# Attention probabilities: the normalisation moves from products with ones on TensorE to GpSimd

**Profile.** How to read it: one execution, slowest core, us unless ns; L and a number is a source line. 1 busy time by engine, 2 the same in 40 slices (tenths; PEclk the granted TensorE clock), 3 DMA queues, 4 the chain that set the end, 5 groups by cost and what they waited for, 6 DMA issues and landing times.

```text
span 2795.9 us, 51223 instructions; the slowest of 8 cores (2787.7 to 2795.9 us)
## 1 busy us (share of the span) xinstructions
PE 2713.3 (97%) x18404; PEld 1732.4 (62%) x18404; DVE 1449.8 (52%) x3209; ACT 932.0 (33%) x1984; POOL 516.5 (18%) x774
## 2 busy tenths in 40 slices
PE   5999999999999999999999999999999999999996
PEld 2655665666666666666665656766666666666663
DVE  0266448655355535543563565476544553554456
ACT  1476127332033103310354663173311330331136
POOL 1131036100000000000063301261000001000026
PEclk9999999999999999999999999999999999999998
DMA  9622723444433343334429425434444435444532
GB/s 133 135 47 47 201 46 61 91 71 77 79 65 72 58 84 69 65 59 83 74 36 221 83 51 156 92 61 91 74 93 89 83 62 91 76 73 74 90 70 118
DMA packets 81827, 237.72 MB, mean 85 GB/s; under 512 B 11386, under 2 KB 25986, under 8 KB 81026
## 3 DMA queue, kind: packets, MB, share of 16 engines
q0 software_dynamic: 63200, 191.02, 39.2%
q1 hardware_dynamic: 18370, 43.33, 4.7%
HBM read 407.56 MB, written 20.19 MB: 153 GB/s over the span
## 4 chain that ended last, share of the span: by engine, by line
PE 92%; ACT 2%; issue 2%; DVE 2%; DMA 2%; POOL 0%; ACTq 0%; DVEq 0%; POOLq 0%
PE ps L757 57%; PE ps L814 22%; PE ps L793 4%; PE ps L802 4%; PE ps L772 1%; DMA X<-xg 1%; PE ps L851 1%; PE ps L926 1%; PE ps L876 1%; PE ps L832 1%; DMA slab<-w_in 1%; PE ps L882 0%; ACT xT L1055 0%; ACT X L1048 0%; ACT xT L1062 0%
## 5 line engine op out<-in xcount | busy, mean ns | idle before, releaser
L757 PE MATMUL ps<-X,slab 128*128 128x386 bf16 (+6 forms) x10944 | 1692.2, 316 | 43.5 <-DMA slab<-w_in 21.7
L757 PEld LDWEIGHTS ps<-X,slab 128*128 128x128 bf16 x10944 | 1059.3, 97 | 660.5 <-issue 81.5
L814 PE MATMUL ps<-H,slab 128*128 128x384 bf16 (+2 forms) x4224 | 647.4, 313 | 0.0
L993 ACT ACTIVATE scr<-ps,fcw_s 128x384 f32<-128x384 f32 (+2 forms) x528 | 292.4, 555 | 1028.9 <-PE ps L757 1027.3
L814 PEld LDWEIGHTS ps<-H,slab 128*128 128x128 bf16 x4224 | 411.3, 97 | 223.1 <-issue 0.7
L1270 DVE SCALAR_TENSOR_TENSOR scr<-ps,fcw_s,scr 128x384 f32<-128x384 f32 (+2 forms) x528 | 307.9, 583 | 358.4 <-ACT scr L993 355.2
L1273 DVE SCALAR_TENSOR_TENSOR scr<-ps,fcw_s,scr 128x384 f32<-128x384 f32 (+2 forms) x528 | 308.8, 585 | 56.1 <-DVE scr L1270 1.4
L1406 POOL DMA_DIRECT2D slab<-w_up x88 | 47.4, 538 | 919.7 <-PE ps L757 683.7
L1280 DVE TENSOR_TENSOR H<-scr 128x384 bf16<-128x384 f32 (+2 forms) x264 | 142.4, 539 | 98.7 <-ACT scr L1011 69.2
L1021 ACT ACTIVATE scr<-xT 128x384 bf16<-128x384 f32 (+2 forms) x192 | 94.2, 498 | 210.8 <-DVE xT L1227 88.5
L1452 POOL TENSOR_TENSOR H<-H,xT 128x384 f32<-128x384 f32 (+2 forms) x168 | 147.0, 875 | 35.2 <-DVE xT L1248 9.2
(11 more groups left out here) (173 smaller groups left out, 1494.9 us busy)
## 6 DMA issues: line engine op xcount, KB each, us to landing
slab<-w_up POOLq DMA_DIRECT2D x176, 512.0 KB, 7.0
slab<-w_dn POOLq DMA_DIRECT2D x96, 384.0 KB, 5.9
slab<-w_in POOLq DMA_DIRECT2D x56, 512.0 KB, 9.4
slab<-w_o POOLq DMA_DIRECT2D x32, 512.0 KB, 8.1
xT<-xr SPq DMA_DIRECT2D x16, 563.0 KB, 18.8
slab<-w_dl POOLq DMA_DIRECT2D x16, 512.0 KB, 6.9
xT<-spill SPq DMA_DIRECT2D x16, 499.0 KB, 14.8
xT<-gtab SPq DMA_DIRECT2D x4, 1024.0 KB, 14.0
```

What stands on the lines that cost most here:

```text
L757: mm = e.matmul(PSB[s.bank][:, 0:n], lhsT=core.weights(s.slab, k, s.mcol * 128, 128), rhs=core.X(k, s.lo, s.hi), start=(k == 0), stop=(k = ...
L814: mm = e.matmul(PSB[s.bank][:, 0:n], lhsT=core.weights(s.slab, i, s.mcol * 128, 128), rhs=core.H(c, s.lo, s.hi), start=(i == 0), stop=(i = ...
L993: e.activation(out=M.scr[s.buf][:, 0:m], in_=PSB[s.bank][:, 0:m], func=AF.Copy, scale=core.fcw(l, PR0[s.b] + s.j + s.t * NPAIR, 0)).then_i ...
```

**Starting point.**

- time, median of 3 runs: 2795.04 us (lowest 2794.16)
- the profiled execution: time, span: 2797.53 us, 2795.9 us on its slowest core
- spans of the 8 cores: 2787.7 to 2795.9 us
- busy: TensorE matmul, VectorE, ScalarE, GpSimd: 2713.3, 1449.8, 932.0, 516.5 us
- share of TensorE in the chain that ended last: 92%

**Task.**

```python
def _sink_attend(q, k, v, dist, valid, bias_by_dist, sinks):
    s = jnp.einsum('...qhgd,...khd->...hgqk', q, k).astype(jnp.float32) * ATTN_SCALE
    bias = bias_by_dist[jnp.clip(dist, 0, WINDOW - 1)]            # (Q, K, H)
    ...
    s = jnp.where(valid, s + bias, NEG_INF)
    sink = sinks.astype(jnp.float32).reshape(KV_HEADS, GROUP, 1, 1)
    m = jnp.maximum(jnp.max(s, -1, keepdims=True), sink)
    p = jnp.exp(s - m)
    p = (p / (jnp.sum(p, -1, keepdims=True) + jnp.exp(sink - m))).astype(v.dtype)
    return jnp.einsum('...hgqk,...khd->...qhgd', p, v)

def _layer(x, ...):
    z = x @ w_in                                                     # (B, L, IN_W)
    q, k, v, gb, gc, h, pin = jnp.split(z, idx, -1)
    a = _swa_prompt(q, k, v, bias_by_dist, sinks)     # blocks of 128 queries against 256 keys
    c = gb * _dwconv3(u_ext, conv_w)                  # u_ext: gc * h, and the rows before it
    pm = _pool_mix(p_ext, pos0, pool_w, pool_scale)   # trailing means over 2, 4, 8, 16 positions
    mix = jnp.concatenate([a, c, pm], -1) @ w_o
    x = _ln(DEEPNORM_ALPHA * x + mix, ln1_g, ln1_b)
    ...                                               # the gated ConvFFN, and a second _ln
```

**Patch.** The sum of a row of exponents is now written by the exponent's own instruction on ScalarE (the sink in column 0 is part of the row), in place over the scores. VectorE takes the reciprocals of four sums at a time, and GpSimd multiplies the four heads of a half unit by them, 128x1024 in one instruction, and writes the probabilities in bf16. The transposes wait for that. The products with ones, the logarithm and the second exponential are gone; what the value products leave in bank 7 is copied out by ScalarE instead of multiplied by VectorE. The scores of the next unit wait for GpSimd, as it now reads their buffer, and VectorE writes the sink column again for each half unit. The first transposes of a unit and the copy out come one side step later than before. Dense tiles keep four banks during attention.

```diff
--- before.py
+++ after.py
@@ -108,7 +108,8 @@
 
 
 
-ONES = "tile att sums aev aatt aln vev vatt vln gwin gv0 gln".split()
+
+ONES = "tile att sums aev aatt aln vev vatt vln gwin gv0 gln gatt".split()
 SIXTEENS = ("ident sk skd prat dtab kcT veff vrow pw cw psc stc stp lnp fcw stf spill oconv opool oks offno").split()
 FAMILIES = dict(slab0=NSLOT, slab1=NSLOT, xp=len(XPIECES), xt=NCH, g=2, okp=2, ovp=2, offnt=2, oy=NOUT)
 Counts = collections.namedtuple("Counts", ONES + SIXTEENS + list(FAMILIES))
@@ -285,30 +286,32 @@
             bank_free[6] = (K.aatt if ab else K.vatt, ("cp", l, u, ab))
 
         def pv(u):
-            step("pv", l=l, u=u, arg=units[u], free=(bank_free.get(7), bank_free.get(3)))
-            bank_free[7] = (K.vatt, ("o", l, u))
-            bank_free[3] = (K.aatt, ("ln", l, u))
+            step("pv", l=l, u=u, arg=units[u], free=bank_free.get(7))
+            bank_free[7] = (K.aatt, ("o", l, u))
+
+        def recip(u, hf):
+            step("recip", l=l, u=u, j=hf, arg=units[u])
 
         def pv_out(u):
             step("pv_out", l=l, u=u, arg=units[u])
 
         for u in range(nu + 2):
+            if 1 <= u <= nu:
+                recip(u - 1, 1)
             if u < nu:
-                gp = units[u][0]
-                if u == 0 or units[u - 1][0] != gp:
-                    step("sink", l=l, u=u, t=gp)
                 scores(u, 0)
                 yield
-            if 1 <= u <= nu:
-                transp(u - 1, 0)
             if u >= 2:
                 pv(u - 2)
             yield
             if u < nu:
+                recip(u, 0)
                 scores(u, 1)
+            if 1 <= u <= nu:
+                transp(u - 1, 0)
+            yield
             if u >= 2:
                 pv_out(u - 2)
-            yield
             if 1 <= u <= nu:
                 transp(u - 1, 1)
                 yield
@@ -527,7 +530,6 @@
                 buf_free[buf] = (K.ovp[b - LB + 1], l)
             tick()
         release()
-        ctr["ring"] = 3
         step("vrow", l=l)
         side.append(attention(l))
         nun = 2 * len(range(R0, NP, 128)) * 4 + 14
@@ -847,7 +849,7 @@
                 for j in range(4):
                     i = (j // 2) * 4 + (j % 2) * 2 + s.j
                     o = (ch * 4 + j) * 128
-                    w.wait_ge(K.aatt, ("e", l, s.u, i))
+                    w.wait_ge(K.gatt, ("p", l, s.u, j // 2))
                     mm = e.transpose(out=tb[0:kk, o:o + nq], in_=O.P[0:nq, s.u % 2, i, ch * 128:ch * 128 + kk],
                                      identity=M.ident_b[0:nq, 0:nq])
             mm.then_inc(*K.att.did(("t", l, s.u, s.j)))
@@ -857,31 +859,23 @@
             w.wait_ge(K.vev, ("one", l))
             w.wait_ge(K.aev, ("v", l, blk))
             w.wait_ge(K.gv0, ("v", l, blk - 1)) if half or blk > 2 else w.wait_ge(K.vev, ("pad", l))
-            for ab in range(2):
-                kv = 2 * gp + ab
-                if ab == 0:
-                    w.wait_ge(K.vatt, ("cp", l, s.u, 0))
-                else:
-                    w.wait_ge(K.aatt, ("cp", l, s.u, 1))
-                for ch in range(2):
-                    kk = 128 if ch == 0 else nq
-                    b = blk - 1 + ch
-                    vt = O.V0 if ch == 0 else O.V
+            if s.free is not None:
+                w.wait_ge(*s.free)
+            w.wait_ge(K.vatt, ("cp", l, s.u, 0))
+            w.wait_ge(K.aatt, ("cp", l, s.u, 1))
+            for ch in range(2):
+                kk = 128 if ch == 0 else nq
+                b = blk - 1 + ch
+                vt = O.V0 if ch == 0 else O.V
+                for ab in range(2):
+                    kv = 2 * gp + ab
                     if nq == 128:
                         rhs = O.PT[0:kk, s.u % 2, ab, ch].rearrange("p j q -> p (j q)")
                     else:
                         rhs = O.PT[0:kk, s.u % 2, ab, ch, :, 0:nq]
-                    if ab == 0 and ch == 0 and s.free[0] is not None:
-                        w.wait_ge(*s.free[0])
                     mm = e.matmul(PSB[7][ab * 64:ab * 64 + 64, 0:4 * nq], lhsT=vt[0:kk, b, kv * 64:kv * 64 + 64], rhs=rhs,
                                   start=(ch == 0), stop=(ch == 1))
-                    if ab == 1 and ch == 1:
-                        mm.then_inc(*K.att.did(("pv", l, s.u)))
-                    if ab == 0 and ch == 0 and s.free[1] is not None:
-                        w.wait_ge(*s.free[1])
-                    mm = e.matmul(PSB[3][ab * 64:ab * 64 + 64, 0:4 * nq], lhsT=O.onerow[0:kk, 0:64], rhs=rhs,
-                                  start=(ch == 0), stop=(ch == 1))
-            mm.then_inc(*K.att.did(("den", l, s.u)))
+            mm.then_inc(*K.att.did(("pv", l, s.u)))
         elif s.kind == "d1":
             w.wait_ge(K.vev, ("kc", l))
             for gp in range(2):
@@ -936,7 +930,7 @@
 def scalar_program(e, w, core, steps):
     K, M, O, half = core.K, core.M, core.O, core.half
     PSB = M.PSB
-    NP, NT, H0 = core.geo.NP, core.geo.NT, core.geo.H
+    NP, NT, BASE = core.geo.NP, core.geo.NT, core.geo.BASE
     tb = PSB[6][:, :].bitcast(BF16)
     for s in steps:
         l = s.l
@@ -1052,8 +1046,9 @@
             nk = 128 + nq
             for i in range(s.j * 4, s.j * 4 + 4):
                 w.wait_ge(K.vatt, ("s", l, s.u, i))
-                e.activation(out=O.P[0:nq, s.u % 2, i, 0:nk], in_=O.S[0:nq, i, 0:nk], func=AF.Exp, scale=-1.0,
-                             bias=M.small[0:nq, 8 * (s.u % 2) + i:8 * (s.u % 2) + i + 1]).then_inc(*K.aatt.did(("e", l, s.u, i)))
+                c = 8 * (s.u % 2) + i
+                e.activation(out=O.S[0:nq, i, 0:nk], in_=O.S[0:nq, i, 0:nk], func=AF.Exp, scale=-1.0, bias=M.small[0:nq, c:c + 1],
+                             accum_out=M.small[0:nq, 16 + c:17 + c]).then_inc(*K.aatt.did(("e", l, s.u, i)))
         elif s.kind == "transp":
             gp, q0, nq = s.arg
             if s.j == 1:
@@ -1066,15 +1061,11 @@
                     e.activation(out=O.PT[:, s.u % 2, 1, 0, :, 0:nq], in_=t4[:, 0, :, 0:nq], func=AF.Copy)
                     e.activation(out=O.PT[0:nq, s.u % 2, 1, 1, :, 0:nq], in_=t4[0:nq, 1, :, 0:nq],
                                  func=AF.Copy).then_inc(*K.aatt.did(("cp", l, s.u, 1)))
-        elif s.kind == "pv":
+        elif s.kind == "pv_out":
             gp, q0, nq = s.arg
-            rden = M.rden[:, 0:4 * nq]
-            w.wait_ge(K.att, ("den", l, s.u))
-            if s.u:
-                w.wait_ge(K.vatt, ("o", l, s.u - 1))
-            e.activation(out=rden, in_=PSB[3][:, 0:4 * nq], func=AF.Ln).then_inc(*K.aatt.did(("ln", l, s.u)))
-            w.wait_ge(K.aatt, ("ln", l, s.u))
-            e.activation(out=rden, in_=rden, func=AF.Exp, scale=-1.0).then_inc(*K.aatt.did(("r", l, s.u)))
+            w.wait_ge(K.att, ("pv", l, s.u))
+            e.activation(out=M.H[:, 4 * gp:4 * gp + 4, q0 - BASE:q0 - BASE + nq],
+                         in_=PSB[7][:, 0:4 * nq].rearrange("p (j q) -> p j q", j=4), func=AF.Copy).then_inc(*K.aatt.did(("o", l, s.u)))
         elif s.kind == "d2":
             w.wait_ge(K.skd, 0)
             w.wait_ge(K.vatt, ("d2a", l))
@@ -1314,28 +1305,30 @@
                 last = e.tensor_tensor(out=M.H[:, a:a + nn, NP - BASE:NT - BASE], in0=cs[:, 0, s0:s0 + nn], in1=cs[:, 1, s0:s0 + nn], op=ALU.mult)
                 s0 = s1 + 1
             last.then_inc(*K.vev.did(("sffn", l, b)))
-        elif s.kind == "sink":
-            gp = s.t
-            w.wait_ge(K.vatt, "nsk")
-            if s.u:
-                w.wait_ge(K.aatt, ("e", l, s.u - 1, 7))
-            e.tensor_copy(out=O.S[:, :, 0], in_=M.nsk[:, l, gp * 8:gp * 8 + 8])
         elif s.kind == "scores":
             gp, q0, nq = s.arg
             nk = 128 + nq
+            h0 = 4 * s.j
             w.wait_ge(K.g[gp], l)
+            w.wait_ge(K.vatt, "nsk")
+            if s.u:
+                w.wait_ge(K.gatt, ("p", l, s.u - 1, s.j))
+            e.tensor_copy(out=O.S[:, h0:h0 + 4, 0], in_=M.nsk[:, l, gp * 8 + h0:gp * 8 + h0 + 4]).then_inc(*K.vatt.did(("sink", l, s.u, s.j)))
             for jj in range(2):
                 for ab in range(2):
                     i = s.j * 4 + jj * 2 + ab
                     if jj == 0:
                         w.wait_ge(K.att, ("s", l, s.u, s.j, ab))
-                    if s.u:
-                        w.wait_ge(K.aatt, ("e", l, s.u - 1, i))
                     c = 8 * (s.u % 2) + i
                     e.tensor_tensor_reduce(
                         out=O.S[0:nq, i, 1:nk], in0=PSB[4 + ab][0:nq, jj * 256 + 1:jj * 256 + nk], in1=O.G[0:nq, gp * 8 + i, 1:nk],
                         scale=-1.0, scalar=M.nsk[0:nq, l, gp * 8 + i:gp * 8 + i + 1], op0=ALU.add, op1=ALU.min,
                         accum_out=M.small[0:nq, c:c + 1]).then_inc(*K.vatt.did(("s", l, s.u, i)))
+        elif s.kind == "recip":
+            gp, q0, nq = s.arg
+            c = 8 * (s.u % 2) + 4 * s.j
+            w.wait_ge(K.aatt, ("e", l, s.u, 4 * s.j + 3))
```

(17 more changed lines are left out.)

**Forecast.** The prediction took TensorE as full where the change acts, its work counting almost one to one. From 2795 us it took 29 for removed products and 2 for the fourth bank, added 13 for waits: 2777 us, range 2758 to 2800.

**Effect.** Run time went up by 2.4%.

The changed kernel takes 2862.2 to 2863.2 us against 2793.4 to 2796.3 us: a ratio of 1.0243, 95% interval 1.0226 to 1.026, slower by 2.4%. Core 7's span is 2857.2 us, against 2795.9 us before.

What follows compares the result with a forecast made beforehand.

Steps and rivals of the forecast that it cites:

- The removed work: TensorE in attention: four products with ones per unit go, 0.86 us a unit, 29 us over 34 units.
- GpSimd keeps up over most of the stage: Attention: two GpSimd products per unit, 4.6 to 6.4 us, fit in a unit's 8.4 us, except in the pooling stretch.
- The way to the other side: GpSimd products slowed by VectorE to 4 us each, transposes 1 to 2 us late, 2815 us; no chance of its own.
- the stretch with window sums alone: Pooling stretch, windows 8 and 16: GpSimd falls behind, transposes wait 5 to 8 us per layer; 13 us in the sum.
- ScalarE comes out roughly even: ScalarE per unit: loses logarithm and exponential, 0.587 and 0.632 us, gains a copy and eight row-sum reads; no net term.
- the fourth bank for dense tiles: Dense tiles woven into attention: a fourth bank gives perhaps 2 us more.

**Why the prediction was wrong.**

The forecast was 2777 us (2758 to 2800), faster by 0.6%; the kernel takes 2862 to 2863 us, slower by 2.4%. The main cause: the transposes start late, and TensorE stands idle for them. Probabilities that are normalised ahead of the transposes reach them later, through one more instruction in VectorE's queue and one on GpSimd. And the changed order, which moves the first transposes of a unit a side step later and so gives this new link time, puts them near the second ones, which need the same PSUM bank. On core 7 TensorE's idle time (span less busy time) grew from 82.6 to 137.4 us, and the transposes' own waits from 8.5 to 58.1 us.

Either part costs by itself. With the order of before put back and all else of the change kept, the kernel took 2881.6 us; when the transposes then waited for the exponent alone, and GpSimd's full products stood off their way, it took 2819.4 us: the link cost 62 us. The changed order alone, put into the kernel before, cost 44 us. In the change as it is the two hide each other: its order makes it 19 us faster than with the order of before, and no run took the link out of it, so how its 68 us divide between them is not shown.

**The removed work was sized at twice its cost.** The prediction took 0.215 us for each product with ones, 29 us for 34 units. The rows it read carry x2: two products of 64 output columns in 0.215 us. Eight products, values and ones, took 1.00 us and four took 0.55 us. Leaving the products with ones out of 32 of the 34 units of the kernel before won 10 us. The Trainium skill, "TensorE: Matmul & The Clock Gate", Part 3, says that matmuls that fill a part of the array can run concurrently when they are placed on different parts of it; the spacing here agrees, 0.125 us for a 512-column product of half the width against 0.17 us for a 384-column one of full width (2.77 us for 16).

**"GpSimd keeps up over most of the stage" is about throughput, and the loss is latency.** This step fails by the most. GpSimd did keep up: its product took 1.88 us where 2.3 to 3.2 were estimated, and it idled 74 us before 36 products in the first layer. What came late was its input. In one place of the run with the order of before and GpSimd's product cut to 8 columns (0.24 us), the row sums were ready at 212.1 us and the reciprocal ran at 216.56, behind a convolution tile in VectorE's queue that itself waited for ScalarE and TensorE. That run still took 2844.6 us, 37 us more than with the transposes off the link. The way to the other side that the prediction named, products of 4 us beside a busy VectorE and a time of 2815 us, had late transposes right and their cause wrong.

**The waits were put in the stretch with window sums alone, 13 us in all.** They came in all stretches: TensorE was busy 42.81 us of 50 even from 200 to 250 us, where GpSimd has no window sums, against 49.70 before. In the worst stretch, 150 to 200 us, it was 37.57 us, so that part was right in place.

**The change of order was not priced at all.** The prediction speaks of no step that the order moves. Put by itself into the kernel before, it cost 44 us: 2838.9 against 2794.6. The first transposes of a unit then stand one side step ahead of the second ones, and VectorE's copy out of their bank stands behind four score instructions; in the changed kernel the reciprocal and the sink column stand there too, and TensorE waited 43.4 us for that copy. Listing the copy first removed most of that wait and won only 10 us, as the transposes then waited for GpSimd and the value products for ScalarE's copy; with GpSimd's product cut to 8 columns as well the two edits won 49 us.

**Gaps cost more than their length.** A 16-matmul tile took 4.27 us after a gap of 3.69 us, at a mean granted clock of 0.60, and 2.59 us at 1.00. Core 7's span grew by 61.3 us, of which 54.8 us are idle time of TensorE. Its busy time grew by the other 6.5 us (2713.3 to 2719.8), although the removed products, 12.8 us of busy time where they were left out of the kernel before, were gone: some 19 us of slower work, by estimate. The clock gives about the same: it was 0.94 from 105 to 300 us and 0.92 from 1560 to 1760 us, against 0.98 from 105 to 300 us and 0.99 from 1560 to 1700 us before, and (0.98 - 0.94) x 195 and (0.99 - 0.92) x 200 make some 22 us.

**"ScalarE comes out roughly even" held for its busy time and is open for the rest.** It was busy for 933.5 us, against 932.0 before. But with the transposes waiting for the exponent alone and GpSimd's product cut to 8 columns the kernel still took 2807.9 us, some 23 us above 2785, which is 2795 less the 10 us of products. TensorE's waits there are for ScalarE's copy of the transposes, 19.5 us against 8.5, and for VectorE's scores, 6.1 against 0.9. Four exponents now start 0.49 us apart and took 1.72 us in all before, that is 0.41 us apart ((1.72 - 0.50) / 3), as each is followed by the read of its row sum, so this is a likely reason, but no run took the row sums away. Nor was the fourth bank for dense tiles, forecast at 2 us, tried alone.

**What to carry to other kernels.**

When an instruction moves to an idle engine, ask when its input arrives and who waits for its output, and not only whether the engine has room: each link of a chain is delayed by all that stands ahead of it in its engine's in-order queue. Two uses of one PSUM bank need the copy between them early in its engine's queue, so a step moved later to relieve one wait can make another. And when rows say x2, count the instructions before taking a spacing as a price: what a whole sequence takes, up to the next start, is safer.

**What was not expected of the hardware.**

VectorE's copy of four fp32 columns took mostly 0.14 to 0.17 us by itself, and 1.83 us when it began 0.09 us after a GpSimd product, ending within 0.05 us of it. The Trainium skill, "SBUF — State Buffer", section "Who interferes with whom", says that a VectorE copy may claim the port pair that GpSimd uses, and that whoever comes second is blocked until the other's instruction ends; this row agrees. So do the others: of the 68 such copies on core 7, the 14 that began while a GpSimd product (1) or window sum (13) ran took 0.64 to 1.83 us, and each ended 0.03 us after it. The score instructions did not slow down beside GpSimd: the 126 of them that ran wholly within a GpSimd product took 0.44 to 0.49 us, as long as by themselves (0.48 us at 207.64 us, with a product from 207.42 to 209.31 us). A GpSimd product of 128x1024 with a second operand of one value per head took 1.88 us, 1.84 ns a column, where window sums with two full operands took 0.896 us for 396, 2.26 ns a column.
